# Two-layer decoder: four small moves of order on SyncE, ScalarE and VectorE

## The diff under test

Four moves, each acting once in each layer. The store of the state-space state waits for a new semaphore, which VectorE signals at the end of its program of that stage, and no longer for the state itself. In the project stage one `F.copy` comes after the two activations of the RG-LRU output gate (square root, GELU), and no longer before them. In the prompt stage VectorE takes the maximum of group (1, 0) before the division of group (0, 1). The reading of the page numbers of pair 3 moves from the end of SyncE's program of the prompt stage into the sample stage, behind the key loads of pair 1.

```diff
@@ ssd_stage, sync
             F.load(sp, 7)
-            sp.wait_ge(s("ssd_state_used"), 2)
+            sp.wait_ge(s("ssm_out_ready"), 1)
             sp.dma_start(K.d["o_ssm"][l], hout[:, :, :, :]).then_inc(s("ssm_stored"), 16)
@@ ssd_stage, end of vector
                                        op0=ALU.mult, op1=ALU.mult)
+            dve.wait_ge(s("ssd_state_used"), 2)
+            dve.sem_inc(s("ssm_out_ready"), 1)
@@ mla_project_stage, scalar
             copy_own_part(range(2, 5))
+            lru_output_gate_on_scalar(K, act, U)
             F.copy(act)
-            lru_output_gate_on_scalar(K, act, U)
             copy_own_part(range(5, 6))
@@ mla_prompt_stage, sync
             F.load(sp, 4)
-            A.pages[3] = page_numbers(K, sp, 3)
@@ mla_prompt_stage, vector
             divide(0, 0)
+            maximum(1, 0)
             divide(0, 1)
-            maximum(1, 0)
             maximum(1, 1)
@@ mla_sample_stage, sync
                     load_keys(K, sp, l, g, A.pages[n], A.keys)
+                if n == 1:
+                    A.pages[3] = page_numbers(K, sp, 3)
```

## The program it belongs to

```python
def decoder_layer(x, c, pos, lp, lb, st):
    mod = (jax.nn.silu(c) @ lp['w_mod'] + lp['b_mod']).reshape(bsz, 6, D_MODEL)
    sh1, sc1, g1, sh2, sc2, g2 = [mod[:, j, None] for j in range(6)]
    h = rmsnorm(x, lp['norm1_g']) * (1.0 + sc1) + sh1
    y, new = token_mixers(h, pos, lp, lb, st)      # h @ w_in, then the four mixers
    x = x + g1 * y
    h = rmsnorm(x, lp['norm2_g']) * (1.0 + sc2) + sh2
    x = x + g2 * hier_moe(h, lp)
    return x, new
...
# token_mixers, the parts that the change touches
h, lru1 = rglru(xl, r, ig, lp['lru_a'], pos, lru0)
y_d = (hseq * jax.nn.gelu(ly.astype(F32))).astype(dtp)
...
s = jnp.where(k_pos[None, :] <= qp[:, None], s, -jnp.inf)
p = jax.nn.softmax(s, axis=-1)                     # prompt: 256 keys; samples: 1024 paged keys + own
```

## Where the time went without the edit

| quantity | value |
|---|---|
| median of 3 runs | 1873.27 us (1872.13 to 1880.6) |
| profiled execution, its own time | 1872.13 us |
| its span | 1870.0 us, mean granted TensorE clock 0.978 |
| busy: PE, DVE, ACT, POOL | 94%, 39%, 20%, 5% |
| DMA | 438.15 MB, mean 234 GB/s |
| ssd stage, layer 0: last vector work ends; state store issued; the next block's first matmul | 294.23; 294.21; 301.59 us |
| project stage, layer 0: PE idle between it and the prompt stage | 0.64 us |
| prompt stage, layer 0: SyncE's last transfer issued by; PE's last matmul ends | 479.64; 485.64 us |
| prompt stage: eight filler matmuls inside it (473.86 us) | 2.42 us |
| granted clock from 484 to 489 us, and from 489 to 494 us | 0.97, 0.69 |
| sample stage, layer 0: last key load of pair 1 issued by | about 505.3 us |

### Profiler output for the unedited kernel

How to read it: one execution, slowest core, us unless ns; L and a number is a source line. 1 busy time by engine, 2 the same in 40 slices (tenths; PEclk the granted TensorE clock), 3 DMA queues, 4 the chain that set the end, 5 groups by cost and what they waited for, 6 DMA issues and landing times. The chain is left out here.

```text
span 1870.0 us, 22865 instructions
## 1 busy us (share of the span) xinstructions
PE 1762.3 (94%) x8662; PEld 1075.6 (58%) x8662; DVE 726.5 (39%) x1551; ACT 383.0 (20%) x655; POOL 86.7 (5%) x103
## 2 busy tenths in 40 slices
PE   6999999999899989999999999999989899999996
PEld 3666666756557754433376666676665576543334
DVE  2163155767333242321134242566553242332213
ACT  1023021234230031111111132122441202211112
POOL 0000000011000001111000000000110000111110
PEclk9999988999999999999999999999999999999999
DMA  8656443242676857999946654324448573499994
GB/s 330 204 199 240 161 124 107 91 180 86 197 246 257 360 209 289 424 421 423 360 167 208 210 193 146 106 70 139 155 131 256 214 301 149 184 416 424 423 420 157
DMA packets 116078, 438.15 MB, mean 234 GB/s; under 512 B 19450, under 2 KB 60698, under 8 KB 88706
## 3 DMA queue, kind: packets, MB, share of 16 engines
q1 hardware_dynamic: 94786, 413.28, 58.9%
q10 hardware_dynamic: 12256, 13.19, 2.1%
q0 software_dynamic: 8928, 10.22, 1.6%
HBM read 428.53 MB, written 30.41 MB: 245 GB/s over the span
## 5 line engine op out<-in xcount | busy, mean ns | idle before, releaser
L383 PE MATMUL ps<-s_proj_and_h,w_in_tiles 128*128 128x320 f32 x1280 | 350.5, 434 | 1.5 <-DVE s_proj_and_h L241 1.5
L383 PEld LDWEIGHTS ps<-s_proj_and_h,w_in_tiles 128*128 128x128 f32 x1280 | 241.3, 190 | 115.3 <-issue 16.7
L187 PE MATMUL ps<-s_proj_and_h,w_in_tiles 128*128 128x320 f32 x960 | 285.6, 446 | 9.8 <-PEq L1450 7.5
L187 PEld LDWEIGHTS ps<-s_proj_and_h,w_in_tiles 128*128 128x128 f32 x960 | 182.0, 195 | 89.7 <-issue 24.5
L2334 PE MATMUL ps<-s_proj_and_h,t_ex_xf 128*64 128x512 f32 x1024 | 226.0, 594 | 3.0 <-ACT t_ex_xf L2495 1.7
L2334 PEld LDWEIGHTS ps<-s_proj_and_h,t_ex_xf 128*64 128x64 f32 x1024 | 74.3, 137 | 144.7 <-issue 142.6
L1932 PE MATMUL ps<-s_proj_and_h,w_merge 128*128 128x320 f32 x512 | 138.5, 433 | 0.0
L1932 PEld LDWEIGHTS ps<-s_proj_and_h,w_merge 128*128 128x128 f32 x512 | 97.6, 191 | 40.9 <-issue 0.6
L2359 PE MATMUL ps<-w_down_slots,t_ex_hf 128*64 128x512 f32 x512 | 116.9, 598 | 2.5 <-DVE t_ex_hf L2466 1.0
L2464 DVE TENSOR_TENSOR t_ex_hid<-t_ex_hid,ps 128x256 f32<-128x256 f32 x32 | 13.5, 421 | 232.7 <-ACT t_ex_hid L2507 232.7
L211 PE MATMUL ps<-s_k_causal,s_k_ones 128*128 128x320 f32 x246 | 82.7, 484 | 11.1 <-PEq L1818 4.2
(11 more groups left out here) (487 smaller groups left out, 2004.5 us busy)
## 6 DMA issues: line engine op xcount, KB each, us to landing
s_proj_and_h<-w_gate_up SPq DMA_DIRECT2D x56, 2048.0 KB, 21.3
w_in_tiles<-w_in SPq DMA_DIRECT2D x140, 512.0 KB, 3.6
w_down_slots<-w_down SPq DMA_DIRECT2D x60, 1024.0 KB, 19.9
w_mod_panels<-w_mod SPq DMA_DIRECT2D x32, 1024.0 KB, 7.8
page_keys<-pages_k SPq DMA_DIRECT2D x128, 144.0 KB, 3.6
s_proj_and_h<-w_gate_up SPq DMA_DIRECT2D x16, 1024.0 KB, 19.5
w_merge<-w_branch SPq DMA_DIRECT2D x14, 1024.0 KB, 5.1
s_proj_and_h<-w_mod SPq DMA_DIRECT2D x8, 1024.0 KB, 15.3
```

The source lines that it names most:

```text
L187: mm = pe.matmul(K.ps[:, self.BANKS[i % 2], 0:T], self.win[:, j, k, :], K.h[:, k, :], start=(k == 0), stop=(k == KD - 1))
L383: mm = pe.matmul(K.ps[:, n % BANKS, 0:T], win[:, j, k, :], K.h[:, k, :], start=(k == 0), stop=(k == KD - 1))
```

## Measured

Run time went up by 0.53%.

The changed kernel takes 1886.01 us (median of 7 runs, 1880.52 to 1894.86) against 1875.77 us of the kernel before, measured beside it. The ratio is 1.0053, with a 95% interval of 1.003 to 1.0076: about 10 us slower. The profiled executions have spans of 1881.3 and 1870.0 us. The work did not grow: PE is busy 1761.1 us, where it was 1762.3.

What follows compares the result with a forecast made beforehand. PE, 94% busy, was taken to bound the kernel, so time follows the waits ending last on it. Terms: +0.2 +3.4 +3.2 -10.4 +5.8 = +2.2 us, giving 1875.5 us, range 1868 to 1882.

Steps and rivals of the forecast that it cites:

- the prediction's terms for this move: Moving the page-number reads: -10.4 us from removal at the prompt stage's end, +5.8 us from late keys in the sample stage.
- what the moved reads give back: Sample stage: pair 2's first keys arrive near 521.6 us, where PE wanted them at 518.68; about +2.9 us a layer.
- The lateness: Sample stage, SyncE: pair 2's first keys go out at 514.2 us and not 507.18.
- The loading: Sample stage: issue of pair 2's first keys ends near 518.1 us, plus 3.5 us to land, so near 521.6.
- The room: Sample stage: PE wants pair 2's first keys at 518.68 us.
- What the reads gave where they were taken away: End of prompt stage: shorter PE waits and faster filler matmuls give about 4.2 and 6.2 us back, 10.4 in all.
- The copy of a filler tile: Project stage: PE's product group waits for its bank until near 450.2 us, absorbing an old 0.27 wait; +1.7 us a layer.
- The softmax order: Prompt stage: a 2.15 us maximum precedes the division PE's transposes need; +1.6 us a layer, no longer hidden behind SyncE.
- The store of the state: State-space stage: store issued at 294.21 us now waits for vector work ending at 294.23; about +0.1 us a layer.
- The strongest slower way: Late keys idle PE 3 us or more in both layers, clock falls, later loads slip: 1884 us; slower, chance 0.07.
- the five terms of the sum: Both layers: store +0.2, copy +3.4, softmax order +3.2, reads removed -10.4, late keys +5.8 us.
- the fifth: Sample stage, late keys after the moved reads: +5.8 us over both layers.

## Review

### Why the prediction was wrong

The prediction added four edits to +2.2 us, 1875.5 us in a range of 1868 to 1882, and gave slower by over 0.5% a chance of 0.07. The kernel took 1886.01 us.

**Main cause.** The 16 reads of page numbers keep SyncE busy for 9.4 us in the sample stage, just when it should load the next pair's keys. PE then waits 6.64 us for them in layer 0 and 6.36 us in layer 1, and runs the first matmuls behind the wait at a low clock (3.62 and 3.42 us for eight, where 1.89 is usual). With the reads left out of the changed kernel, and pair 3 on pair 2's pages, the time fell to 1869.56 us, 0.39% below the kernel before, where the changed kernel stands 0.53% above it; the two sample stages fell by 16.2 us. With the reads alone put back in their old place, and the other three edits kept, the kernel took 1875.53 us, no different from before. With the reads alone moved, the stages from projection to samples took 1.9 us more than before, where the prediction's terms for this move make 4.6 less.

**The failing step: what the moved reads give back.** The prediction took 2.9 us a layer, 5.8 in all. Measured: 8.47 and 7.76 us, 16.2 in all. Of the difference 7.2 us are longer waits for the keys and 3.3 us are the low clock behind them. The wait is lateness of the start, plus time to load, minus the room that PE leaves:

| layer 0, us | predicted | measured in the changed kernel |
|---|---|---|
| pair 2's first keys sent after their buffer is free | 7.2 | 509.27 - 501.97 = 7.30 |
| from the first of the eight sent to the last landed | 3.9 + 3.5 = 7.4 | 519.00 - 509.27 = 9.73 |
| PE wants them after the buffer is free | 518.68 - 507.00 = 11.68 | 512.36 - 501.97 = 10.39 |
| wait | 2.9 | 6.64 |

- The lateness was right to 0.1 us, in part by luck: the reads took 9.4 us and not 8.9, and SyncE was free for them 2.1 us before the buffer was, and not 1.7.
- The loading was 2.3 us too short. In the changed kernel the eight were issued in 4.9 us, not 3.9, and the last landed 4.8 us after its issue had ended, not 3.5. No row of this place stood behind the 3.5, and one was there: in the kernel before, these same eight transfers went from 507.18 to 516.53, 9.4 us from the first issue to the last landing, with ScalarE's value loads beside them and a DMA share of 1.04. Single ones landed 3.9 to 5.8 us after they were issued, the last one last. In the changed kernel the DMA share was 1.03 at 335 GB/s in the last 5 us of PE's wait.
- The room was 1.3 us too large. Before, PE stood 1.25 us waiting for pair 1's second keys, between the two marks. That wait is 0.83 to 1.75 us in the two kernels that read the numbers in the prompt stage, and at most 0.38 us in the four that don't; so it vanished, and PE came sooner to the keys that were late. A wait counted as part of the slack is not slack. The row of the kernel before:

```profile
509.97 1.94 PE L1686 MATMUL ps<-page_keys,u_mla_qs 128*64 128x512 f32 x8 [1.25 <-DMA page_keys<-pages_k]
```

- The low clock behind the wait was named, but in the way to the slower side and not in the sum. Behind the 6.64 and 6.36 us it came: 3.62 - 1.89 = 1.7 us and 3.42 - 1.89 = 1.5 us. In the stretch of pure waiting the granted clock was 0.66, and the matmuls next to it ran nearly twice as long, as at 1.2 and not 2.4 GHz. The Trainium skill, page "TensorE: Matmul & The Clock Gate", Part 1, says that the low rate is the default and that activity lifts it, with no level between the two. The trace agrees with the two levels, by 3.62 against 1.89 us.

**What the reads gave where they were taken away.** Predicted 10.4 us; measured 12.4. The prompt stage without them fell from 27.57 to 24.83 and from 28.49 to 24.83 us (6.4 in all), and the sample stage, with the reads in neither place, from 60.62 to 58.23 and from 61.63 to 58.01 (6.0). Mechanism and sign were right. Two sizes were not: the waits for pair 1's keys, 1.25 and 1.12 us, went away too and were not in the sum, and for layer 1 the prediction's own numbers make (4.23 - 0.64) + (4.61 - 2.42) = 5.8 us and not the 6.2 that it states, so 10.0 in all.

**The copy of a filler tile, put behind the two gate activations.** PE waits longer for the PSUM bank that the copy empties. Predicted +1.7 us a layer, measured +1.50 (58.14 to 59.65 us, PE waiting 1.85 us for the bank). Right.

**The softmax order, a maximum ahead of the division that PE waits for.** Predicted +1.6 us a layer once SyncE no longer hides it, measured +1.35 (24.83 to 26.19 us for the prompt stage, PE's wait 0.65 to 2.00 us). With the reads back in their old place it is hidden: 27.00 us, where the stage took 27.57. Right, and so was the statement that it had been hidden.

**The store of the state, behind the last vector work of its stage.** Predicted +0.1 us a layer. PE's wait at the end of that stage was 3.48 and 3.42 us before and 3.39 and 3.35 after: nothing to be seen. No run has this edit alone.

**The strongest slower way.** The prediction named late keys with a low clock behind them, 1884 us, and gave slower by over 0.5% a chance of 0.07. It was the outcome, but for the later pairs: behind the first long wait PE waited for keys no longer than 0.40 us. Four of the five terms of the sum held to 2 us, but the fifth is a difference of numbers near 10 us, and its error of 10.4 us is most of the range's width of 14.

The sum as measured, over both layers: +3.0 for the copy, +2.7 for the softmax order, -12.4 for the reads taken away, +16.2 for the reads put in: +9.5 us.

### What to carry to other kernels

Before work moves off the end of a stage to "where the queue is idle", compare its length with the queue's slack there. Here SyncE had about 2 us before the next pair's buffer was free, and 9.4 us of reads. Split in two portions the same reads cost 2.2 and 1.4 us a layer (58.2 and 58.0 us for the sample stage without them, 60.4 and 59.4 with), and the kernel took 1871.22 us.

Take the landing time of a transfer from the transfers at that place, with their neighbours running, and take the last of the group that is waited for: here 5.8 us in the kernel before, where the page's median over all key loads is 3.6. Count the slack between two marks without the waits that the change itself removes. When the change makes a wait, look up what the clock did behind waits of that size, in several traces if there are any. Behind PE's waits of 4.23, 5.35, 5.65, 6.36 and 6.64 us it was low each time. Between 2 and 3.5 us it went either way: low behind 2.43 and 3.30 us, full behind 3.39 us, and behind the same wait of 2.00 us for the softmax low once in eight.

An edit that costs nothing may only be hidden behind another. The softmax order cost 0 or 1.35 us a layer, depending on whether SyncE ended the stage.

### What the runs showed of the hardware

Reading 16 page numbers from a table in the chip's memory into SyncE's registers took 9.4 us (from the last key load of pair 1, at 499.9 us, to the next at 509.27), 0.59 us a number.

Eight key transfers of 144 KB that were sent one behind the other beside ScalarE's loads of values needed 8.3 to 10.3 us from the first issue to the last landing (pair 2's first eight, both layers of six kernels). A single one landed in 2.1 us at best and, in the kernel before and the changed one, 6.5 at worst. The Trainium skill, page "DMA: Bandwidth & Descriptors", section "Anatomy of one DMA — SWDGE (gpsimd) path", gives a fit of 2.0 us plus bytes over 436e3 per us for one transfer on the software path. For 144 KB that is 2.3 us as an estimate. These transfers are SyncE's and not on that path; the 2.1 us of one alone is near it, and the medians of 2.7 to 4.7 us in the groups of eight are not. For a burst the measured times decide.

The state-space stage of layer 0, to which no edit adds measurable time, took 61.8 to 68.0 us in the six profiled kernels (from its first transposes to the first matmul behind it; before 66.37, changed 63.41), with the same program on PE. The granted clock from 230 to 250 us was 0.74 in the kernel before and 1.00 in the changed one. Behind that stage PE waited 3.48 us before and 3.39 us in the changed kernel, and the granted clock of the next 1.5 us was 0.50 and 1.00. So where the low clock falls differs from execution to execution. That can be a good part of the scatter in the timed runs (14 to 16 us in each changed or partly changed kernel, 22.6 us in the 31 of the kernel before), though no run shows how much; it is the reason why the stages, and not the spans, were compared here.
